# First mixing tile scaled and turned inside the attention, last tile mixed by halves

## What was changed

Tile 0's group scales are computed by ScalarE in the attention's third last round, applied by VectorE in the second last, and turned by TensorE behind the attention's last unit, still ahead of the barrier. For this the gain row is loaded ahead of the output weights, VectorE copies the weights of the last two units instead of ScalarE, and tile 0 has buffers of its own. Behind the barrier the two copies of tile 0 stand between slices of the weight split. The last tile's mixing is cut into two column halves, and the second half into two parts with routing and turns between them; routing starts on the first half of the turned rows.

```diff
-        by_dve = [soft(U) and (G - piece0[U]) % 2 == 1 for G, (U, _) in enumerate(pieces)]
+        by_dve = [(soft(U) and (G - piece0[U]) % 2 == 1) or U >= NU - 2 for G, (U, _) in enumerate(pieces)]
...
+                sp.dma_start(mixw["gmo"], a["g_mix_out"].partition_broadcast(P)).then_inc(mixw["gmo_loaded"], 16)
                 for i in two:
                     sp.dma_start(mixw["w_out"][i], wv[:, :, 512 * i:512 * i + 512]).then_inc(mix_loaded, 16)
-                sp.dma_start(mixw["gmo"], a["g_mix_out"].partition_broadcast(P)).then_inc(mix_loaded, 16)
...
-                sp.wait_ge(mix_loaded, 16 * 7)
+                sp.wait_ge(mix_loaded, 16 * 6)
...
+                pe.wait_ge(opened, stuck[NU])            # TensorE, behind the last unit
+                pe.wait_ge(mixw["m_normed"], 1)
+                for half in two:
+                    for j in range(4 * half, 4 * half + 4):
+                        mm = pe.transpose(score[:, 0, P * j:P * j + P], mixw["m2"][:, P * j:P * j + P], ident[:, :])
+                    mm.then_inc(mixw["m_turned"], 1)
...
+                    if x + 3 == NU:                      # ScalarE
+                        act.wait_ge(written, NU - 4)
+                        group_scale(act, c, merged[:, 0, :], mixw["m2"], mixw["sm"][:, 0, :], mixw["act_chain"], 0)
+                        act.sem_inc(mixw["m_scale"], 1)
...
+                    if x == NU - 2:                      # VectorE
+                        dve.wait_ge(mixw["gmo_loaded"], 16)
+                        dve.wait_ge(mixw["m_scale"], 1)
+                        norm_heads(dve, merged[:, 0, :], mixw["sm"][:, 0, :], mixw["gmo"], mixw["m2"]).then_inc(mixw["m_normed"], 1)
...
-                turn_merged(0)                           # TensorE, mixing
-                for n in range(NT + 1):
-                    if n < NT:
-                        mix(n)
-                    if n > 0:
-                        turn_rows(n - 1)
-                    if n + 1 < NT:
-                        turn_merged(n + 1)
-                    if n > 0:
-                        route(n - 1)
+                for n in range(NT - 1):
+                    mix(n, 0)
+                    mix(n, 1).then_inc(mixed, 1)
+                    if n > 0:
+                        turn_rows(n - 1)
+                    turn_merged(n + 1)
+                    if n > 0:
+                        route(n - 1)
+                n = NT - 1
+                mix(n, 0).then_inc(half_mixed, 1)
+                turn_rows(n - 1)
+                mix(n, 1, range(0, KD // 2))
+                route(n - 1)
+                turn_last(0)
+                mix(n, 1, range(KD // 2, KD)).then_inc(mixed, 1)
+                turn_last(1)
+                route(n)
...
-                group_scale(0)                           # ScalarE, mixing
-                split(0)
-                copies(tm, mT[0], m_turned, mixed, 0, 0, m_copied)
-                split(1)
+                act.wait_ge(m_turned, 2)
+                copy_first(0)
+                split(0, range(0, 2))
+                copy_first(1)
+                split(0, range(2, KD))
+                split(1)
...
+                    if n == NT - 1:                      # VectorE, residual of the last tile
+                        dve.wait_ge(half_mixed, 1)
+                        dve.tensor_tensor(h[:, n, 0:512], om[:, 0, :], xr[:, n % 2, 0:512], ALU.add).then_inc(half_ready, 1)
+                        take_logits(n - 1)
+                        copy_last(0)
+                        dve.wait_ge(mixed, n + 1)
+                        dve.tensor_tensor(h[:, n, 512:D], om[:, 1, :], xr[:, n % 2, 512:D], ALU.add).then_inc(half_ready, 1)
+                        copy_last(1)
+                        return
...
-                norm_heads(0)                            # VectorE, mixing
-                lower_weights(0)
-                lower(0)
+                lower(0, (0,))
+                lower_weights(0, range(0, 2))
+                lower(0, (1,))
+                lower_weights(0, range(2, KD))
                 lower_weights(1)
```

More of the change, by code:

```diff
@@ L751, in sample_values, with group_scale, norm_heads @@
     return mm
+def group_scale(act, c, row, sq, sm, chain, base):
+    s = Steps(act, chain, base)
+    for g, (h0, nh) in enumerate(GROUPS):
+        s.then(act.activation(sq[:, 0:HD * nh], row[:, HD * h0:HD * (h0 + nh)], ACT.Square, accum_out=sm[:, g:g + 1]))
+    s.then(act.activation(sm[:, 0:1], sm[:, 0:1], ACT.Ln, bias=c["eps"][:, :], scale=1.0 / (HD * HA)))
+    s.then(act.activation(sm[:, 1:3], sm[:, 1:3], ACT.Ln, bias=c["eps"][:, :], scale=1.0 / (HD * HB)))
+    s.then(act.activation(sm[:, :], sm[:, :], ACT.Exp, scale=-0.5))
+def norm_heads(dve, row, sm, gmo, m2):
+    for g, (h0, nh) in enumerate(GROUPS):
+        cols = slice(HD * h0, HD * (h0 + nh))
+        ins = dve.scalar_tensor_tensor(out=m2[:, cols], in0=row[:, cols], scalar=sm[:, g:g + 1], in1=gmo[:, cols],
+                                       op0=ALU.mult, op1=ALU.mult)
+    return ins
 def heads(nc, c, a, dram, merged, released, early, late, mixw):
@@ L1253, in mixing @@
         xn = sb("xn", [P, 2, D])
-        m2 = sb("m2", [P, D])
-        mT = [sb(f"mT{u}", [P, KD, P], F32R) for u in two]
-        mT_low = [sb(f"mT_low{u}", [P, KD, P], F32R) for u in two]
+        rest_m2 = sb("m2", [P, D])
+        m2 = [mixw["m2"]] + [rest_m2[:, :]] * (NT - 1)
+        pair_mT = [sb(f"mT{u}", [P, KD, P], F32R) for u in two]
+        pair_low = [sb(f"mT_low{u}", [P, KD, P], F32R) for u in two]
+        mT = [mixw["mT"]] + [pair_mT[n % 2][:, :, :] for n in range(1, NT)]
+        mT_low = [mixw["mT_low"]] + [pair_low[n % 2][:, :, :] for n in range(1, NT)]
         hT = sb("hT", [P, KD, P])
         sq = mixw["spare"][:, 0:D]
-        sm = sb("sm", [P, 2, 3])
+        sm = mixw["sm"]
         sh = sb("sh", [P, 2])
         zeros = mixw["spare"][0:ROWS, D:D + D // 4]
-        tm = ps("tm", [P, 2, 512])
-        tx = ps("tx", [P, 2, 512])
+        tm, tx = (mixw["score"][:, i, :].rearrange("p (u n) -> p u n", u=2) for i in two)
         om = ps("om", [P, 2, 512])
@@ L1267, in mixing @@
         x_loaded = [sem(f"x_loaded{u}") for u in two]
-        act_chain = sem("act_chain")
+        act_chain, m_scale, m_normed, m_turned = (mixw[n] for n in ("act_chain", "m_scale", "m_normed", "m_turned"))
         row_chain = sem("row_chain")
         w_scaled = sem("w_scaled")
-        m_scale = sem("m_scale")
-        m_normed = sem("m_normed")
-        m_turned = sem("m_turned")
         m_copied = sem("m_copied")
@@ L1285, in mixing @@
         logits_ready = sem("logits_ready")
+        half_mixed = sem("half_mixed")
+        half_ready = sem("half_ready")
         counts_i = {n: sb(n + "_i", [P, w], mybir.dt.int32) for n, w in COUNTS}
@@ L1320, in turn_merged, with mix, turn_last @@
                 def turn_merged(n):
-                    turn(lambda j: m2[:, P * j:P * j + P], tm, m_normed, m_lowered, n, m_turned)
+                    turn(lambda j: m2[n][:, P * j:P * j + P], tm, m_normed, m_lowered, n, m_turned)
                 def turn_rows(n):
                     turn(lambda j: h[:, n, P * j:P * j + P], tx, h_ready, h_copied, n, h_turned)
[L1326 to L1336, removed]
+                def mix(n, half, ks=range(KD)):
+                    pe.wait_ge(m_lowered, 2 * n + (1 if n == 0 and half == 0 else 2))
+                    wait(pe, h_ready, n)
+                    for k in ks:
+                        if n == 0 and half == 0 and k == KD // 2:
+                            pe.wait_ge(m_lowered, 2)
+                        if n == 0:
+                            pe.wait_ge(w_lowered, KD * half + k + 1)
+                        for i, (ms, ws) in enumerate(((mT, w_low), (mT_low, w_high), (mT, w_high))):
+                            mm = pe.matmul(om[:, half, :], ms[n][:, k, :], ws[half][:, k, :],
+                                           start=(k == 0 and i == 0), stop=(k == KD - 1 and i == 2))
+                    return mm
+                def turn_last(half):
+                    n = NT - 1
+                    pe.wait_ge(half_ready, half + 1)
+                    wait(pe, h_copied, 2 * (n - 1) + half + 1)
+                    for j in range(4 * half, 4 * half + 4):
+                        mm = pe.transpose(tx[:, half, P * (j % 4):P * (j % 4) + P], h[:, n, P * j:P * j + P], c["ident"][:, :])
+                    mm.then_inc(h_turned, 1)
                 def route(n):
@@ L1340, in route @@
                         pe.wait_ge(w_scaled, 1)
-                    pe.wait_ge(h_copied, 2 * n + 2)
+                    pe.wait_ge(h_copied, 2 * n + (1 if n == NT - 1 else 2))
                     wait(pe, logits_ready, n)
                     for k in range(KD):
+                        if n == NT - 1 and k == KD // 2:
+                            pe.wait_ge(h_copied, 2 * n + 2)
```

(74 more changed lines are left out.)

## What the kernel has to compute

```python
merged = concatenate([rms_norm(og) for og in outs], axis=-1)   # three groups of heads, each with its own norm
merged = merged * g_mix_out
h = h + merged @ w_out                                          # 1152 x 1024 times 1024 x 1024
xn = rms_norm(h, norm_ffn)                                      # rows for the experts
logits = xn @ [w_router_group | w_router_expert] + bias         # 20 columns
```

## The kernel as it stood

| what | before |
|---|---|
| median of 3 runs | 1335.17 us (1334.82 to 1335.35) |
| profiled execution, its time / its span | 1336.78 us / 1335.2 us |
| TensorE busy (matmuls) | 1217.0 us, 91% |
| VectorE busy | 609.1 us, 46% |
| ScalarE busy | 508.2 us, 38% |
| last instruction of the attention ends | 688.81 us |
| eight transposes of a tile near the end of the mixing | 1.04 us |
| TensorE busy in 711.5 to 815.0 us (tiles 0 to 7 of the mixing) | 101.79 us of 103.5 |
| first instruction of the experts' stage | 839.39 us |

### One profiled run, no edit

One profiled execution on the slowest core, in us unless ns is written; L12 is line 12 of the kernel. 1 busy time (PEld: TensorE's weight loads), 2 busy tenths in 40 slices (PEclk: granted clock), 3 DMA queues, 4 the chain that ended last, 5 costly groups with the idle time before them and its releaser, 6 DMA issues. The chain is left out here.

```text
span 1335.2 us, 19682 instructions
## 1 busy us (share of the span) xinstructions
PE 1217.0 (91%) x7464; PEld 962.1 (72%) x7464; DVE 609.1 (46%) x1096; ACT 508.2 (38%) x1078; POOL 116.2 (9%) x196
## 2 busy tenths in 40 slices
PE   6999999999988999887869999269999999989997
PEld 4878888887655656555547888268999999957776
DVE  5733664210355455697854333633333333323443
ACT  5622323221555565666664333322222222213221
POOL 2000000000000000000034000121111111013110
PEclk9999999999999999998989999569999999989999
DMA  8623453414555666444189841267888788733231
GB/s 295 194 69 99 136 156 103 132 48 152 195 178 183 213 207 167 158 161 128 35 271 241 265 173 48 79 179 266 273 276 262 258 256 268 240 117 103 106 108 47
DMA packets 100400, 228.41 MB, mean 171 GB/s; under 512 B 23018, under 2 KB 50677, under 8 KB 94176
## 3 DMA queue, kind: packets, MB, share of 16 engines
q1 hardware_dynamic: 77631, 161.26, 36.0%
q0 software_dynamic: 16160, 53.50, 13.9%
q10 hardware_dynamic: 6528, 12.58, 3.6%
HBM read 171.55 MB, written 57.71 MB: 172 GB/s over the span
## 5 line engine op out<-in xcount | busy, mean ns | idle before, releaser
L1745 PE MATMUL moe_gu<-moe_xT,moe_room 128*128 128x208 f32 x1024 | 189.6, 344 | 0.6 <-ACT moe_xT L1847 0.6
L438 PE MATMUL zp<-w_low,x_high 128*128 128x512 f32 x432 | 175.5, 406 | 11.8 <-DVE w_low L586 9.5
L1745 PEld LDWEIGHTS moe_gu<-moe_xT,moe_room 128*128 128x128 f32 x1024 | 183.3, 193 | 2.7 <-ACT moe_xT L1847 0.9
L438 PE MATMUL zp<-w_high,x_low 128*128 128x512 f32 x432 | 171.7, 397 | 0.0
L438 PE MATMUL zp<-w_high,x_high 128*128 128x512 f32 x432 | 171.5, 397 | 0.0
L521 ACT ACTIVATE z<-zp,ssx 128x512 f32<-128x512 f32 x54 | 37.2, 689 | 205.0 <-PE zp L438 205.0
L1014 PE MATMUL heads_turn<-ident,heads_prob 128*128 128x128 f32 x596 | 89.1, 283 | 23.8 <-ACT heads_probT L1083 23.2
L438 PEld LDWEIGHTS zp<-w_low,x_high 128*128 128x128 f32 x432 | 81.9, 190 | 32.3 <-DVE x_low L581 11.7
L1083 ACT ACTIVATE heads_probT<-heads_turn 128x512 f32<-128x512 f32 (+2 forms) x136 | 71.7, 544 | 81.9 <-PE heads_turn L1014 81.8
L1945 DVE COPY moe_y<-moe_yp 104x512 f32<-104x512 f32 x64 | 44.3, 692 | 118.2 <-PE moe_yp L1757 118.2
L438 PEld LDWEIGHTS zp<-w_high,x_high 128*128 128x128 f32 x432 | 81.9, 189 | 19.7
(11 more groups left out here) (315 smaller groups left out, 2106.3 us busy)
## 6 DMA issues: line engine op xcount, KB each, us to landing
moe_room<-in_w_gu SPq DMA_DIRECT2D x16, 2048.0 KB, 9.8
moe_room<-in_w_ed POOLq DMA_DIRECT2D x16, 1024.0 KB, 11.2
scratch_grouped<-z POOLq DMA_DIRECT2D x32, 416.0 KB, 22.8
scratch_grouped<-moe_y SPq DMA_DIRECT2D x16, 832.0 KB
h<-in_w_in ACTq DMA_DIRECT2D x24, 512.0 KB, 4.9
scratch_qkT<-ring SPq DMA_DIRECT2D x36, 256.0 KB, 2.6
heads_ckT<-in_cache_kT SPq DMA_DIRECT2D x9, 1024.0 KB, 5.0
heads_cv<-in_cache_v SPq DMA_DIRECT2D x9, 1024.0 KB, 5.0
```

The source lines that it names most:

```text
L438: mm = pe.matmul(zp[:, U % 3, :], xs[:, k, n * P:n * P + P], ws[g % 2][:, k, :], start=(k == 0 and i == 0), stop=(k == KD - 1 and i == 2))
L1745: mm = pe.matmul(gu[:, u, side, BS * f:BS * f + BS], wgu[u][:, k, DE * side + P * f:DE * side + P * f + P], xT[u][:, k, :], start=(k == 0 ...
```

## A guess before measuring

Where the change acts, a chain of small steps was taken to bound the kernel, with TensorE idle before the first mixing matmul. 8.1 us there plus 1.9 at the last tile made 10.0: 1325.2 us, range 1322.5 to 1328.2.

## On the chip

Run time went down by 0.52%.

| | before | after |
|---|---|---|
| median | 1335.26 us (6 runs) | 1327.94 us (6 runs: 1326.22, 1326.37, 1326.76, 1329.12, 1329.69, 1330.72) |
| ratio to before | | 0.9948, 95% interval 0.9933 to 0.9963 |
| profiled execution, its time / its span | 1336.78 / 1335.2 us | 1326.22 / 1324.6 us |

The ratio is worth 1335.2 x 0.0052 = 6.9 us, with 4.9 to 8.9 us in the interval; 10.0 us were forecast. One of the six executions before took 1508.01 us and does not count in the ratio; the other five took 1334.48 to 1335.61 us. The profile after is that of the fastest of the six executions.

What follows compares the result with a forecast made beforehand.

Steps and rivals of the forecast that it cites:

- the stretch between the barrier and the first mixing matmul: Between attention and mixing: first matmul about 1.9 us behind the barrier instead of 10.4, saving 8.5 us, 8.1 net.
- a barrier that opens later: End of attention: tile 0's eight transposes now stand ahead of the barrier and may hold it 0.4 us.
- The last tile by halves: End of mixing: tile 7's routing and half of tile 8's work go ahead of the last matmul, saving 1.9 us.
- The step that failed: Mixing, behind its first matmul: TensorE is nearly always busy, so an earlier start should be kept to the end.
- begin at half clock: Start of the mixing: matmuls expected at half clock as before, granted 0.50 in 700.40 to 704.00.
- the 1 us more: Start of the mixing: if the shorter idle time keeps the clock up, 1 us more is gained.
- The way to the other side: Loads before the barrier: gain row delays weights, barrier waits some 11.5 us longer, about 1336.7 us; unlikely, slower given 0.02.

## Afterwards

### Why the prediction's sum was sound and its time too low

**What the change gains.** The main cause of the gain is the stretch between the barrier and the first mixing matmul, in which tile 0 was scaled, turned and split: 10.39 us before, 2.19 after. The prediction counted 8.1 us for it, net of a barrier that opens later. The profiles give 8.2 us less 0.25 us for the later barrier (counted from the attention's last matmul). The prediction had put 0.4 us for that down to the transposes of tile 0, and there only the size came out: the barrier waits for the last of the mixing's loads, which landed at 690.2 us while the transposes ended at 689.55. The last tile by halves was counted at 1.9 us; put into the kernel before by itself it gained 1.9 us in the times (0.3 to 3.5 in the interval) and shortened its stretch from 20.85 to 18.89 us in the profile. The sum of 10.0 us was sound as a count of the steps removed.

**The step that failed** is the sentence that the mixing keeps TensorE nearly always busy, so that an earlier start should be kept to the end. The measured ratio of 0.9948 is worth 6.9 us, and the predicted time of 1325.2 us was too low by 2.7 us against the median of 1327.94. In the first profile after, TensorE did stay busy (103.50 us of 711.5 to 815 us), but two things that the change brought along took part of the lead back, and the prediction had put both at nothing.

1. *The mixing's matmuls became up to 2% slower.* The small buffer of tile 0's scales was put ahead of the mixing's buffers and moved them by 32 bytes. Matmuls with a median of 389 ns took 393 to 397, a round of one tile 14.85 instead of 14.64 us, and the nine tiles together about 2 us. With the scales in an old buffer, so that the mixing's large buffers stood at their addresses of before, the medians were 389 ns again and the round 14.63 us; against the same kernel with the moved addresses (the gate weights loaded later in both) the mean of the times fell by 3.5 us. The matmuls account for about 2 us of that. This is shown for the addresses as a whole; why 32 bytes matter stays open. With the scales' buffer padded to 64 bytes the round came back only to 14.70 us. DMA traffic is not the reason: in 803 to 810 us of the profile after, with a DMA share of 0.01, the matmuls follow each other at 0.233 us on the mean, and at 0.231 us in 736 to 760 us, with a share above 0.9. The Trainium skill, page SBUF — State Buffer, section Terms, says that engines and DMAs reach this memory through separate ports; the trace agrees, with that stretch.

2. *The mixing now runs earlier against the same transfers.* In 736 to 766 us the DMA share is 0.78 to 0.99 with or without the change. The row norm of one tile waited 0.8 us before for an earlier row store, and 7 to 13 us in four profiles with the first tile moved and the gate weights loaded as before. Waits of up to 9.5 us cost TensorE at most half a microsecond. In an execution with 13.0 us it stood still for 4.0 us, its clock fell to half, and 6.0 us of the lead were lost. The row stores and the two gate loads of 2 MB share one queue. With the gate loads moved behind these stores the wait was gone. The Trainium skill, page DMA: Bandwidth & Descriptors, section Queues, rings and completion order, says that each DMA engine takes the descriptors of a ring in their order. The trace agrees: the store of tile 2's rows, issued behind the first gate load, landed 36.2 us after its issue, and 21.4 us with the gate loads moved. The mean hardly moved (1329.32 against 1329.72 us), so this wait is not what an average execution lacks. That it makes the long executions is shown for one of them, of 1331.84 us; the longest, of 1337.62 us, has no profile.

With both taken away the kernel took 1325.55 us, ratio 0.9926 (0.9906 to 0.9946), or 9.9 us (7.2 to 12.6 in the interval): what the prediction had counted. So the slower matmuls are about 2 us of the missing 3.1; the rest is smaller than the interval of 4.9 to 8.9 us is wide, and no run put the addresses back with the gate weights loaded as before.

**The other points.** The matmuls did begin at half clock in the first profile, as expected, for 3 us; in two of the later profiles they began at full clock, so the 1 us more that the prediction held possible for such a start exists, but not in every execution. The way to the other side (the gain row's slow broadcast, issued first, holds back the barrier) did not come at its price of 11.5 us: the row's issue took 0.43 us ahead of the weights instead of 5.31 behind them, and the barrier opened 0.66 us later in all. But the path was the right one: the loads do end the wait, and their last one landed 20.6 us after the first of the mixing's loads was issued, instead of 20.2. The range was too narrow: 1335.2 us times the ratio is 1328.3 us, just above its upper end of 1328.2, and the median of 1327.94 just below. It left nothing for the scatter of single executions, which in the kernel before alone went from 1331.22 to 1340.50 us in 31 runs, while three runs within half a microsecond had made the time look sharp.

**What the comparison of two profiles would have hidden.** The first profile after was 10.6 us shorter than the one before. Of this, 2.6 us were the clock at the last block of experts, at half behind a pause of 3.3 us in the one execution and at full in the other. All seven profiles that have this pause show how uncertain that is: in 10 us around it the granted clock was 0.66 in three, 0.83 in three and 1.00 only in the first one after the change. With that pause filled by extra matmuls the clock stayed up, and the times spread over 9 us all the same.

### What to carry to other kernels

When a stage is made to start earlier, ask which transfers it will now run beside: the queue ends when it ended before, and the time to spare of each engine that waits for a store is the bound to compare with. A new small buffer in front of large ones moves their addresses; compare the duration of the same matmul in both profiles, and put the new buffer behind or into an old one. Before pricing what stands ahead of a barrier, look which wait ends last there; here it was a load. Compare profiles point by point along the chain, and don't credit a change with a clock that fell elsewhere.

### What was not expected of the hardware

- 32 bytes of shift in the operands' addresses cost 0.0048 us of 0.2275 in each fp32r matmul of 512 columns at full clock, through the whole mixing (0.2323 against 0.2275 us apart); a shift by 64 bytes cost a third of that (0.2291 us). Why is not known.
- The same pause of 3.3 us on TensorE let the granted clock fall to half for part of the time in six of seven profiles (0.59 over 8 us in the kernel before) and left it at 1.00 in one.
- A broadcast row of 4 KB took SyncE 0.43 us to issue ahead of the weights; behind 4 MB of weights the same issue took 5.31 us.
